# A recurrent block's side work re-dealt: high parts of the convolution and four low parts of the recurrence to GpSimd, two gate units one place later

## The chip, the cores and the metric

One core of one Trainium2 chip. The metric is the device time of one execution in microseconds; of the kernel before, three timed executions gave a median of 1838.25 us (1838.12 to 1839.89). Engines are called PE (TensorE), DVE (VectorE), ACT (ScalarE), POOL (GpSimd) and SP (SyncE, which here only issues DMAs).

## The reference, cut to what matters

The whole program is two transformer-like blocks over a sequence of 256 tokens of width 1024, all in float32. The change touches one stage of the second block, the recurrent mixer (`rglru_block`), which is passed once:

```python
def rglru_block(x, w_in, conv_w, conv_b, gate_w, gate_b, lam, w_out):
    y_br, u_br = jnp.split(x @ w_in, 2, axis=-1)
    y = jax.nn.gelu(y_br)
    u = causal_depthwise_conv(u_br, conv_w, conv_b)
    h = rg_lru(u, gate_w, gate_b, lam)
    return (y * h.astype(y.dtype)) @ w_out

def rg_lru(u, gate_w, gate_b, lam):
    ...
    gates = gates + gate_b.astype(jnp.float32)[:, None, None, :]
    rec_gate = jax.nn.sigmoid(gates[0])
    in_gate = jax.nn.sigmoid(gates[1])
    log_a = -LRU_C * rec_gate * jax.nn.softplus(-lam.astype(jnp.float32))
    a = jnp.exp(log_a)
    b = jnp.sqrt(-jnp.expm1(2.0 * log_a)) * (in_gate * uf)
    ...
    _, h = lax.associative_scan(combine, (a, b), axis=1)
    return h
```

The recurrence is 1280 channels wide, ten chunks of 128. Each of the five gate matrices is 256 x 256 for either gate, so gate block n reads the convolved chunks 2n and 2n+1.

## The kernel before

Every activation lies with its features on the 128 partitions and its 256 tokens along the free axis, in chunks of 128x256. Every product is made from pieces of the type float32r, a high part (the value rounded to that type) and a low part (the rest): high times high, high times low and low times high, three matmuls for each 128x128 piece of weights (L533 to L535). So each operand has to be split before PE can use it, and the splits are the side work of the other engines.

**Weights** come as a stream of units through a ring of four slots (`RING`). A unit of this stage is 128x1024 (512 KB); those of the output projection `rg_out` are 128x1280. SP issues the DMA of unit u into `raw` once the low part of unit u-4 has been made (L486, L496). ACT makes the high part (`split`, L1364) once the unit has landed and PE is done with unit u-4. DVE makes the low part with a subtraction of two SBUF tiles (`split`, L2042). PE waits for that low part before it begins the unit (L1200).

**The stage** is a list of 25 units, `RG_ORDER` (L87 to L90): ten `u` units (the branch that is convolved), five `gate` units and ten `y` units (the branch that passes a GELU). Before, the order was u0 to u4, gate0, u5, gate1, u6, u7, gate2, u8, u9, gate3, y0, y1, gate4, y2 to y9. All engines walk the same list, each with its own part of a unit's work, and each in the order written; SP takes its DMAs from it too.

- PE: the first three units together, then 24 matmuls for each unit. A gate unit first waits for the low parts of its two convolved chunks (`act_ready`, L1202) and for the tanhs of the gate before (`gate_tanh`, L1204), whose banks it writes.
- ACT, at a `u` unit: the high part of the convolved chunk before (`conv_hi`, L1969), then u's own copy out of PSUM with bias and scale (L1992), then `split` of the unit four places on. At a gate unit: four tanhs (L1942, L1948), `split`, then four activations of the decays (L1956, L1958). At y0 it takes the square roots of pairs 0 to 3 (L1975), at y2 the last; from y3 on the GELUs (L1981), and at y5 to y9 the high parts of the recurrence's output, `lru_hi` (L1963, 128x512, a pair of chunks at once).
- DVE, at a `u` unit: the convolution, three dependent steps (`conv`, L2801; one input in PSUM, one in SBUF), a wait for its own last step (L2807), and `split`. At a gate unit: `gated` (L2816, two steps with two SBUF inputs), `split`, and from gate1 on `one_plus_a` of the pair before (L2824). Over the `y` units and gate4: five scans (`scan`, L2837), five `lru_product` (L2843) and five low parts `lru_lo` (L2850), 128x512 each.
- POOL: ten low parts of the convolved chunks (`conv_lo`, L3026), 128x256, and four products before the scans (L3035), 128x512. Then nothing until the layer norm that follows.

The projection `rg_out` follows (`into_layer_norm`, L1222, through `project` and `abreast`). Its first two units run side by side: for each of ten chunks k PE makes six matmuls, and it waits for the low part of pair k // 2 before them. The pairs come from `lru_lo`, so the last low part gates chunks 8 and 9.

Of the kernel before, what the change touches and what calls it, by code (L numbers as in the profile page):

```python
# [19 lines left out]
F32 = mybir.dt.float32  # L20
F32R = mybir.dt.float32r
ALU = mybir.AluOpType
ACT = mybir.ActivationFunctionType
AX = mybir.AxisListType

P = 128
S = 256
# [12 lines left out]
RC = 1280 // P  # L40
# [43 lines left out]
    return out  # L84


RG_ORDER = [("u", _k) for _k in range(5)] + [("gate", 0), ("u", 5), ("gate", 1)]  # L87
for _n in range(2, RC // 2 - 1):
    RG_ORDER += [("u", 2 * _n + 2), ("u", 2 * _n + 3), ("gate", _n)]
RG_ORDER += [("y", 0), ("y", 1), ("gate", RC // 2 - 1)] + [("y", _k) for _k in range(2, RC)]  # L90

UNIT0 = starts(STREAM)
# [11 lines left out]
ACT0 = starts([("lat", 3), ("pool", 4), ("mla", 4), ("mem0", 4), ("ff1_00", 16), ("ff1_01", 16), ("na", 8),  # L104
               ("mem1", 4), ("ff1_10", 16), ("ff1_11", 16), ("fi00", FC), ("conv", RC), ("lru", RC // 2),
               ("fi01", FC), ("fi10", FC), ("dil", 8), ("fi11", FC)])
# [69 lines left out]
def build(nc, dram, out):  # L176
    ctx = ExitStack()
    with ctx:
# [10 lines left out]
        y = sb("y", [P, DC, S])  # L189
# [4 lines left out]
        act_hi, act_lo = act_both[:, :, 0, :], act_both[:, :, 1, :]  # L194
        big = sb("big", [P, 40, S])
# [6 lines left out]
        def chunks(t, k, n):  # L202
            return t[:, k:k + n, :].rearrange("p k s -> p (k s)")

        ident = con[:, CCOL["ident"]:CCOL["ident"] + P]
        ones = con[:, CCOL["ones"]:CCOL["ones"] + P]
# [151 lines left out]
        act_hi_ready = sem("act_hi_ready")  # L358
        act_ready = sem("act_ready")
# [53 lines left out]
        conv_done = sem("conv_done")  # L413
# [932 lines left out]
        def _(act):  # L1346
# [614 lines left out]
            def lru_hi(p):  # L1961
                act.wait_ge(lru_out, p + 1)
                nc.scalar.activation(act_hi[:, RC + 2 * p:RC + 2 * p + 2, :], big[:, 2 * p:2 * p + 2, :], ACT.Copy  # L1963
                                     ).then_inc(act_hi_ready, 1)

            def conv_hi(k):

                act.wait_ge(conv_done, k + 1)
                nc.scalar.activation(act_hi[:, k, :], big[:, k, :], ACT.Copy).then_inc(act_hi_ready, 1)  # L1969

            def lru_roots(first, last):

                for p in range(first, last):
# [9 lines left out]

            for n, (kind, i) in enumerate(RG_ORDER):
                u = UNIT0["rg"] + n
                if kind == "u" and i:
                    conv_hi(i - 1)
                if kind == "y" and i == 0:
                    conv_hi(RC - 1)
                act.wait_ge(unit_used, u + 1)  # L1990
                if kind == "u":
                    nc.scalar.activation(big[:, i, :], pt[:, i % 4, 0:S], ACT.Identity, bias=gain("cb", i),  # L1992
                                         scale=gain("cw", 3 * RC + i)).then_inc(conv0, 1)
                if kind == "gate":
                    gates(i)
                split(Pos(u + RING))
                if kind == "u" and i == 2:
                    nc.scalar.activation(warm, eps, ACT.Tanh)
                if kind == "gate":
                    decays(i)  # L2000
                if kind == "y" and i in (0, 2):
                    lru_roots(*((0, RC // 2 - 1) if i == 0 else (RC // 2 - 1, RC // 2)))
                if kind == "y" and i >= 3:
                    for k in {3: (0, 1), 4: (2, 3), 5: (4, 5)}.get(i, (i,)):
                        gelu(k)
                if kind == "y" and i >= 5:
                    lru_hi(i - 5)
            units("rg_out", after=ln_squares(1), hold=True)
            layer_norm(1, UNIT0["rg_out"] + 7 + RING)
            swiglu(0, 1, 2)  # L2010
# [16 lines left out]
        def _(dve):  # L2027
# [799 lines left out]
            def scan(p):  # L2827

                st = chunks(big, 20 + 2 * p, 2)
                dve.wait_ge(lru_root, p + 1)  # L2830
                dve.wait_ge(gated_wide, p + 1)
                if p == 1:
                    v.tensor_tensor(st, st, chunks(big, 2 * p, 2), ALU.mult)
                else:
                    dve.wait_ge(scan_input, (0, 2, 3, 4).index(p) + 1)
                link(v.memset(lru_a(p)[:, S:S + 1], 0.0))
                link(v.tensor_tensor_scan(chunks(big, 30 + 2 * p, 2), lru_a(p), chunks(big, 20 + 2 * p, 2), 0.0,  # L2837
                                          ALU.mult, ALU.add))

            def lru_product(p):  # L2840

                dve.wait_ge(acc_free, ACC0["rg"] + RC + 2 * p + 2)
                v.scalar_tensor_tensor(out=chunks(big, 2 * p, 2), in0=chunks(big, 30 + 2 * p, 2), scalar=0.5,  # L2843
                                       in1=chunks(big, RC + 2 * p, 2), op0=ALU.mult, op1=ALU.mult
                                       ).then_inc(lru_out, 1)

            def lru_lo(p):

                dve.wait_ge(act_hi_ready, ACT0["lru"] + p + 1)
                v.tensor_tensor(act_lo[:, RC + 2 * p:RC + 2 * p + 2, :], big[:, 2 * p:2 * p + 2, :],  # L2850
                                act_hi[:, RC + 2 * p:RC + 2 * p + 2, :].bitcast(F32), ALU.subtract).then_inc(act_ready, 1)

            for n, (kind, i) in enumerate(RG_ORDER):
                if kind == "u":
                    conv(i)
                if kind == "gate":
                    gated(i)
                split(Pos(UNIT0["rg"] + n + RING))
                if kind == "gate" and 0 < i < RC // 2 - 1:
                    one_plus_a(i - 1)  # L2860
                if kind == "y" and i in (0, 2):
                    one_plus_a(RC // 2 - 2 + i // 2)
                if kind == "gate" and i == RC // 2 - 1:
                    scan(1)
                if kind == "y" and 1 <= i <= 4:
                    scan((0, 2, 3, 4)[i - 1])
                if kind == "y" and 5 <= i <= 8:
                    lru_lo(i - 5)
                if kind == "y" and i in (4, 5, 6, 7, 9):
                    lru_product((4, 5, 6, 7, 9).index(i))  # L2870
            lru_lo(RC // 2 - 1)
            units("rg_out", before=into_y_centred(1), hold=True)
            layer_norm(1, UNIT0["rg_out"] + 7 + RING)
# [26 lines left out]
        def _(pool):  # L2900
            g_ = nc.gpsimd
# [91 lines left out]
            def norm_sums(n):  # L2993

                for k in range(1, FIRST_MEAN):
                    pool.wait_ge(acc_free, LN_ACC[n] + k + 1)
                    if k > 1:
                        pool.wait_ge(first_sum, (FIRST_MEAN - 1) * n + k - 1)
                    g_.tensor_tensor(mean_sum, y[:, 0, :] if k == 1 else mean_sum, y[:, k, :], ALU.add
                                     ).then_inc(first_sum, 1)  # L3000

                for k in range(1, DC - 1):
                    pool.wait_ge(lnsq_ready, DC * n + k + 1)
                    if k > 1:
                        pool.wait_ge(sq_sum, 6 * n + k - 1)
                    g_.tensor_tensor(spare[:, 0, :], spare[:, 0, :], spare[:, k, :], ALU.add).then_inc(sq_sum, 1)
                    if k in (4, 5):
                        if k == 5:
                            pool.wait_ge(rest_part, 2 * n + 1)
                        else:  # L3010
                            pool.wait_ge(mean_ready, n + 1)
                        pool.wait_ge(acc_free, LN_ACC[n] + k + 2)
                        g_.tensor_tensor(rest_sum, y[:, 4, :] if k == 4 else rest_sum, y[:, k + 1, :], ALU.add
                                         ).then_inc(rest_part, 1)

                pool.wait_ge(rest_copied, n + 1)
                for k in range(RECENTRED_BY_DVE[n], DC):
                    g_.tensor_tensor(y[:, k, :], y[:, k, :], ln_rest_wide, ALU.subtract).then_inc(recentred, 1)
# [3 lines left out]

            def conv_lo(k):

                pool.wait_ge(act_hi_ready, ACT0["conv"] + k + 1)
                g_.tensor_tensor(act_lo[:, k, :], big[:, k, :], act_hi[:, k, :].bitcast(F32), ALU.subtract  # L3026
                                 ).then_inc(act_ready, 1)
# [3 lines left out]
            for p in (0, 2, 3, 4):  # L3031
                st = chunks(big, 20 + 2 * p, 2)
                pool.wait_ge(lru_root, p + 1)
                pool.wait_ge(gated_wide, p + 1)
                g_.tensor_tensor(st, st, chunks(big, 2 * p, 2), ALU.mult).then_inc(scan_input, 1)  # L3035
            norm_sums(1)
            swiglu_lo(0, 1)
            norm_sums(2)
# [167 lines left out]
```

## Time and profile before

| | |
|---|---|
| median of three timed runs | 1838.25 us |
| time of the profiled execution | 1840.96 us |
| its span, from the first to the last instruction | 1839.2 us |
| mean granted TensorE clock over the span | 0.997 of full speed |
| the recurrent stage in the span | from about 975 us to 1053 us |

The span is what rows of the trace add up to. The profiled execution took 1.8 us more than its span, and 2.7 us more than the median of the timed runs. A row of a timeline gives the start, the duration, the engine and the line, what is written and read, and in brackets the idle time before it and what ended that.

### The profile page before, as it was taken

The numbers are of one execution on the slowest core, as the hardware profiler recorded it, in microseconds if no ns is written. First come the engines' busy times: TensorE is split into PE (matmuls) and PEld (weight loads), VectorE is DVE, ScalarE is ACT, GpSimd is POOL, SyncE is SP. The second block draws the span as 40 slices with busy tenths as digits, with TensorE's granted clock in tenths as the row PEclk, the third lists the DMA queues.
The fourth block names the chain that finished last, engine by engine and source line by source line (L and its number), as shares of the span: only waits on it lengthen the run. The fifth ranks groups of instructions, "written<-read, shape, count | busy, mean of one in ns | idle before, by whom it ended". The sixth has DMA issues, their size and how long they took to land.

```text
span 1839.2 us, 32710 instructions
## 1 busy us (share of the span) xinstructions
PE 1806.0 (98%) x11278; PEld 1598.8 (87%) x11278; DVE 1266.5 (69%) x1934; ACT 1161.9 (63%) x1905; POOL 447.4 (24%) x462
## 2 busy tenths in 40 slices
PE   9999999999999999999999999999999999999998
PEld 8878888898698888888889988889888888788887
DVE  7877676774876857666668867657666677667665
ACT  6476574643655737488638868844688456669853
POOL 5003330230532302011123142113011133442212
PEclk9999999999999999999999999999999999999999
DMA  7525366666443666666644546663666644336662
GB/s 271 163 64 170 115 198 190 186 192 186 127 149 99 192 190 186 192 184 187 217 156 139 187 125 209 197 208 118 205 190 199 202 157 133 115 104 208 193 217 69
DMA packets 87343, 312.15 MB, mean 170 GB/s; under 512 B 10432, under 2 KB 15680, under 8 KB 86976
## 3 DMA queue, kind: packets, MB, share of 16 engines
q1 hardware_dynamic: 86944, 309.01, 54.4%
q8 instruction: 72, 1.18, 0.3%
q10 hardware_dynamic: 288, 1.64, 0.2%
q14 instruction: 39, 0.32, 0.1%
HBM read 309.56 MB, written 1.05 MB: 169 GB/s over the span
## 4 chain that ended last, share of the span: by engine, by line
PE 88%; DVE 5%; ACT 3%; issue 2%; DMA 1%; POOL 1%; SPq 0%; ACTq 0%; DVEq 0%; POOLq 0%
PE pt L539 42%; PE pt L543 21%; PE pt L533 5%; PE pt L534 5%; PE pt L535 5%; DVE w_lo L2042 1%; PE pt L678 1%; PE pt L682 1%; PE pt L680 1%; PE pt L1235 1%; PE pt L1000 1%; DMA raw<-in_mem_k 1%; ACT w_hi L1364 1%; POOL spare L2981 1%; PE pt L1122 1%
## 5 line engine op out<-in xcount | busy, mean ns | idle before, releaser
L2042 DVE TENSOR_TENSOR w_lo<-raw,w_hi 128x1024 fp32r<-128x1024 f32 (+2 forms) x546 | 707.3, 1296 | 262.2 <-ACT w_hi L1364 253.8
L1364 ACT ACTIVATE w_hi<-raw 128x1024 fp32r<-128x1024 f32 (+2 forms) x546 | 596.4, 1094 | 369.0 <-PE pt L543 222.1
L539 PE MATMUL pt<-in_both,w_hi 128*128 128x512 f32 x1914 | 485.1, 393 | 0.9 <-DVE in_both L2764 0.5
L539 PEld LDWEIGHTS pt<-in_both,w_hi 128*128 128x128 f32 x1914 | 342.4, 189 | 61.4 <-DVE in_both L2764 0.9
L539 PE MATMUL pt<-act_both,w_hi 128*128 128x512 f32 x1480 | 374.6, 394 | 0.0
L539 PEld LDWEIGHTS pt<-act_both,w_hi 128*128 128x128 f32 x1480 | 266.0, 189 | 51.0 <-issue 2.8
L543 PEld LDWEIGHTS pt<-in_both,w_lo 128*128 128x128 f32 x1914 | 264.7, 190 | 21.2
L543 PE MATMUL pt<-in_both,w_lo 128*128 128x256 f32 x1914 | 271.0, 282 | 0.0
L2946 POOL TENSOR_TENSOR act_both<-scr,act_both 128x256 f32 x88 | 100.2, 1139 | 474.1 <-ACT act_both L1928 474.1
L543 PEld LDWEIGHTS pt<-act_both,w_lo 128*128 128x128 f32 x1480 | 202.5, 190 | 14.9
L543 PE MATMUL pt<-act_both,w_lo 128*128 128x256 f32 x1480 | 207.2, 282 | 0.0
L533 PE MATMUL pt<-in_both,w_hi 128*128 128x256 f32 x570 | 164.4, 288 | 4.9 <-DVE w_lo L2042 1.5
L534 PE MATMUL pt<-in_both,w_hi 128*128 128x256 f32 x570 | 161.2, 283 | 0.0
L535 PE MATMUL pt<-in_both,w_lo 128*128 128x256 f32 x570 | 161.1, 283 | 0.0
L2783 DVE TENSOR_TENSOR scr<-pt,scr 128x256 f32<-128x256 f32 x176 | 74.5, 423 | 100.7 <-ACT scr L1918 100.5
L533 PEld LDWEIGHTS pt<-in_both,w_hi 128*128 128x128 f32 x570 | 109.1, 191 | 8.9 <-issue 3.6
L533 PE MATMUL pt<-act_both,w_hi 128*128 128x256 f32 x368 | 106.3, 289 | 4.8 <-DVE w_lo L2042 1.3
L534 PEld LDWEIGHTS pt<-in_both,w_hi 128*128 128x128 f32 x570 | 109.3, 192 | 0.1
L535 PEld LDWEIGHTS pt<-in_both,w_lo 128*128 128x128 f32 x570 | 109.2, 192 | 0.0
L1918 ACT ACTIVATE scr<-pt 128x256 f32<-128x256 f32 x176 | 66.5, 378 | 63.1 <-PE pt L543 62.6
L2909 POOL TENSOR_TENSOR y<-x 128x256 f32<-128x256 f32 x40 | 50.4, 1260 | 227.3 <-DVE x L2102 227.3
L2937 POOL TENSOR_TENSOR act_both<-scr,act_both 128x256 f32 x64 | 53.9, 845 | 212.9 <-ACT scr L1800 212.9
(349 smaller groups left out, 2364.7 us busy)
## 6 DMA issues: line engine op xcount, KB each, us to landing
raw<-in_fi SPq DMA_DIRECT2D x176, 512.0 KB, 3.6
raw<-in_ff SPq DMA_DIRECT2D x128, 512.0 KB, 3.6
raw<-in_fo SPq DMA_DIRECT2D x64, 704.0 KB, 4.1
raw<-in_dq SPq DMA_DIRECT2D x24, 512.0 KB, 3.6
raw<-in_mq SPq DMA_DIRECT2D x16, 512.0 KB, 4.0
raw<-in_mo SPq DMA_DIRECT2D x16, 512.0 KB, 3.9
raw<-in_rg_u SPq DMA_DIRECT2D x10, 512.0 KB, 3.5
raw<-in_rg_y SPq DMA_DIRECT2D x10, 512.0 KB, 3.6
```

What stands on the lines that cost most here:

```text
L533: nc.tensor.matmul(o, lhs_hi, rhs_hi, start=start, stop=False)
L534: nc.tensor.matmul(o, lhs_hi, rhs_lo, start=False, stop=False)
L535: return nc.tensor.matmul(o, lhs_lo, rhs_hi, start=False, stop=stop)
L539: nc.tensor.matmul(pt[:, b, :], lhs_hi, both.rearrange("p t s -> p (t s)"), start=start, stop=False)
L543: return nc.tensor.matmul(pt[:, b, 0:S], lhs_lo, both[:, 0, :], start=False, stop=stop)
L1364: nc.scalar.activation(w_hi[:, u.slot(), w], raw[:, u.slot(), w], ACT.Copy).then_inc(hi_split, 1)
L1918: nc.scalar.activation((act_c if m.base % 2 else act_b)[p.base % 2], pt[:, m.base % 4, S:2 * S], ACT.Copy).then_inc(half_copied, 1)
L2042: v.tensor_tensor(w_lo[:, u.slot(), w], raw[:, u.slot(), w], w_hi[:, u.slot(), w].bitcast(F32), ALU.subtract).then_inc(lo_split, 1)
L2783: v.tensor_tensor(t, pt[:, m.base % 4, 0:S], t, ALU.add).then_inc(acc_free, 1)
L2909: g_.tensor_tensor(to[:, k, :], src[:, k, :], src[:, k, :], ALU.mult).then_inc(sq_made if k else sq_ready, 1)
L2937: g_.tensor_tensor(act_lo[:, m(), :], act_b[j % 2], act_hi[:, m(), :].bitcast(F32), ALU.subtract).then_inc(act_ready, 1)
L2946: g_.tensor_tensor(act_lo[:, m(), :], act_c[j % 2], act_hi[:, m(), :].bitcast(F32), ALU.subtract).then_inc(act_ready, 1)
```

## The change

Three edits, all in the recurrent stage. First, `conv_hi` leaves ACT; POOL makes each convolved chunk's high part, as a product of the chunk with a column of ones broadcast over 256 elements, right before its low part. Second, gate1 and gate2 come one unit later in the list (gate1 after u6, gate2 after u8; gate3 keeps its place). Third, the low parts `lru_lo` of pairs 0 to 3 leave DVE for POOL, behind POOL's four products; the high parts `lru_hi` on ACT come one `y` unit later, and on DVE the first `lru_product` stands before the last scan and no more behind it. The fifth low part stays on DVE, behind a wait for the four of POOL.

```diff
-RG_ORDER = [("u", _k) for _k in range(5)] + [("gate", 0), ("u", 5), ("gate", 1)]
-for _n in range(2, RC // 2 - 1):
-    RG_ORDER += [("u", 2 * _n + 2), ("u", 2 * _n + 3), ("gate", _n)]
+RG_ORDER = [("u", _k) for _k in range(5)]
+RG_ORDER += [("gate", 0), ("u", 5), ("u", 6), ("gate", 1), ("u", 7), ("u", 8), ("gate", 2), ("u", 9), ("gate", 3)]
 RG_ORDER += [("y", 0), ("y", 1), ("gate", RC // 2 - 1)] + [("y", _k) for _k in range(2, RC)]
...
-            def conv_hi(k):
-
-                act.wait_ge(conv_done, k + 1)
-                nc.scalar.activation(act_hi[:, k, :], big[:, k, :], ACT.Copy).then_inc(act_hi_ready, 1)
-
...
-                if kind == "u" and i:
-                    conv_hi(i - 1)
-                if kind == "y" and i == 0:
-                    conv_hi(RC - 1)
...
-                if kind == "y" and i >= 5:
-                    lru_hi(i - 5)
+                if kind == "y" and i >= 6:
+                    lru_hi(i - 6)
+            lru_hi(RC // 2 - 1)
...
+                if kind == "y" and i == 4:
+                    lru_product(0)
                 if kind == "y" and 1 <= i <= 4:
                     scan((0, 2, 3, 4)[i - 1])
-                if kind == "y" and 5 <= i <= 8:
-                    lru_lo(i - 5)
-                if kind == "y" and i in (4, 5, 6, 7, 9):
+                if kind == "y" and i in (5, 6, 7, 9):
                     lru_product((4, 5, 6, 7, 9).index(i))
+            dve.wait_ge(act_ready, ACT0["lru"] + RC // 2 - 1)
             lru_lo(RC // 2 - 1)
...
             def conv_lo(k):
 
+                pool.wait_ge(conv_done, k + 1)
+                g_.tensor_tensor(act_hi[:, k, :], big[:, k, :], ones[:, 0:1].broadcast_to([P, S]), ALU.mult).then_inc(act_hi_ready, 1)
                 pool.wait_ge(act_hi_ready, ACT0["conv"] + k + 1)
...
+            for p in range(RC // 2 - 1):
+                pool.wait_ge(act_hi_ready, ACT0["lru"] + p + 1)
+                g_.tensor_tensor(act_lo[:, RC + 2 * p:RC + 2 * p + 2, :], big[:, 2 * p:2 * p + 2, :],
+                                 act_hi[:, RC + 2 * p:RC + 2 * p + 2, :].bitcast(F32), ALU.subtract).then_inc(act_ready, 1)
```

## Rows read from the trace of the kernel before

**Rows 1.** The page, busy time of each engine over the span.

```profile
PE 1806.0 (98%) x11278; PEld 1598.8 (87%) x11278; DVE 1266.5 (69%) x1934; ACT 1161.9 (63%) x1905; POOL 447.4 (24%) x462
```

**Rows 2.** Busy time by stretch, from the first conv to the last low part.

```profile
core 0: us, PE busy (x) PEld busy (x) DVE busy (x) ACT busy (x) POOL busy (x), PEclk, DMA share, GB/s
975.67:1051.43 75.76, 70.69 (x574) 69.06 (x573) 66.06 (x91) 65.38 (x110) 18.27 (x14) 1.00 0.59 185
```

**Rows 3.** Timeline of PE in the stage, the matmuls that had to wait.

```profile
982.10 0.36 PE L533 MATMUL pt<-act_both,w_hi 128*128 128x256 f32 x1 [0.35 <-POOL act_both L3026]
...
989.12 0.35 PE L533 MATMUL pt<-act_both,w_hi 128*128 128x256 f32 x1 [1.04 <-ACT scr L1948]
...
999.15 0.36 PE L533 MATMUL pt<-act_both,w_hi 128*128 128x256 f32 x1 [1.17 <-issue]
...
1044.88 0.38 PE L533 MATMUL pt<-act_both,w_hi 128*128 128x256 f32 x1 [1.29 <-DVE w_lo L2042]
...
1051.49 0.39 PE L533 MATMUL pt<-act_both,w_hi 128*128 128x256 f32 x1 [0.95 <-DVE act_both L2850]
```

**Rows 4.** Waits of DVE, 975.6 to 1051.5 us (total us, times, longest).

```profile
DVE big L2801 <- ACT big L1992: 4.6, 4, 2.0
DVE w_lo L2042 <- ACT w_hi L1364: 3.9, 2, 2.6
DVE act_both L2850 <- ACT act_both L1963: 0.7, 1, 0.7
```

**Rows 5.** Timelines of ACT and of POOL: convolved chunks, and the square roots.

```profile
977.22 0.42 ACT L1969 ACTIVATE act_both<-big 128x256 fp32r<-128x256 f32 x1 [0.63 <-DVE big L2801]
...
977.71 1.44 POOL L3026 TENSOR_TENSOR act_both<-big,act_both 128x256 fp32r<-128x256 f32 x1 [7.82 <-ACT act_both L1969]
...
992.26 0.74 POOL L3026 TENSOR_TENSOR act_both<-big,act_both 128x256 fp32r<-128x256 f32 x1 [4.62 <-ACT act_both L1969]
...
1018.18 2.20 ACT L1975 ACTIVATE big<-big 128x512 f32<-128x512 f32 x4
```

**Rows 6.** Timeline of DVE: one u unit and what follows it, a low part.

```profile
975.67 1.51 DVE L2801 SCALAR_TENSOR_TENSOR big<-pt,par,big 128x255 f32<-128x255 f32 x3 [2.03 <-ACT big L1992]
977.33 1.23 DVE L2042 TENSOR_TENSOR w_lo<-raw,w_hi 128x1024 fp32r<-128x1024 f32 x1
978.47 1.51 DVE L2801 SCALAR_TENSOR_TENSOR big<-pt,par,big 128x255 f32<-128x255 f32 x3
...
1039.54 0.68 DVE L2850 TENSOR_TENSOR act_both<-big,act_both 128x512 fp32r<-128x512 f32 x1
1040.14 0.68 DVE L2843 SCALAR_TENSOR_TENSOR big<-big 128x512 f32<-128x512 f32 x1
```

**Rows 7.** Timelines near 20 us: POOL starts first, then DVE; and POOL after DVE.

```profile
20.02 0.73 POOL L2920 TENSOR_TENSOR y<-y 128x256 f32<-128x256 f32 x1
...
20.10 1.74 DVE L2042 TENSOR_TENSOR w_lo<-raw,w_hi 128x1024 fp32r<-128x1024 f32 x1 [0.49 <-ACT w_hi L1364]
...
1056.14 0.74 POOL L2999 TENSOR_TENSOR scr<-y 128x256 f32<-128x256 f32 x1 [23.29 <-DVE y L2724]
...
1055.64 0.41 DVE L2724 SCALAR_TENSOR_TENSOR y<-x,pt 128x256 f32<-128x256 f32 x1
```

**Rows 8.** Timelines: 128x256 steps of DVE, behind POOL and alone.

```profile
965.74 0.92 DVE L2764 SCALAR_TENSOR_TENSOR in_both<-y,par,in_both 128x256 fp32r<-128x256 f32 x1 [0.18 <-ACT in_both L1892]
...
970.49 0.47 DVE L2764 SCALAR_TENSOR_TENSOR in_both<-y,par,in_both 128x256 fp32r<-128x256 f32 x1
```

**Rows 9.** Timelines: 128x512 products of POOL and what DVE did beside them.

```profile
1020.15 1.30 POOL L3035 TENSOR_TENSOR big<-big 128x512 f32<-128x512 f32 x1
...
1030.62 2.23 POOL L3035 TENSOR_TENSOR big<-big 128x512 f32<-128x512 f32 x1 [6.88 <-DVE big L2824]
...
1030.53 1.23 DVE L2837 TENSOR_TENSOR_SCAN big<-y,big 128x512 f32<-128x512 f32 x1
...
1031.79 2.14 DVE L2042 TENSOR_TENSOR w_lo<-raw,w_hi 128x1024 fp32r<-128x1024 f32 x1
```

## The prediction, made before the change was run

> **What bounds the kernel now.** First the page: PE is busy for 98% of the span, everything else far less [rows 1]. So a change of side work can pay only where PE waits for it. The next view is the stage itself, by stretches: in the 75.76 us from the first convolution step to the last low part PE is busy for 70.7, DVE for 66.1, ACT for 65.4, POOL for 18.3 [rows 2]. Then PE's timeline: five waits there, 0.35, 1.04, 1.17, 1.29 and 0.95, in sum 4.8 us or 0.26% of the kernel [rows 3]. That is the most that the change can win. The two in the middle are gate1 and gate2, too late in ACT's tanhs or in POOL's low parts. The last two stand at the head of the output projection: PE has all its `y` units behind it and waits for DVE, first for a unit's low part, then for the recurrence's last. The end of the stage, 1051.49, is thus DVE's date, and DVE's list has to be added up rather than PE's. The waits of DVE say what that list waits for: ACT alone, 4.6 - 2.0 (the first wait lies ahead of the stretch) + 3.9 = 6.4 or 6.5 us, I take 6.4, and 0.7 for the last high part [rows 4]. POOL is nearly idle, which invites the change.
>
> A `u` unit costs DVE 2.80 us (975.67 to 978.47) [rows 6]; for PE it is 24 matmuls, some 2.88 us. DVE has 0.08 us of room in such a unit, no more.
>
> **Edit 1, high parts to POOL.** Removed: ten ACT steps of 0.42 us [rows 5], and ACT's waits for DVE's convolutions between them. Added: ten POOL steps. Alone such a step of 128x256 with two inputs takes 0.74, behind a running DVE subtraction 1.44 [rows 5]. No row has one with a single broadcast element; I take 0.74. What matters is when it starts. POOL starts 0.09 us after the DVE step that it waits for has ended (1056.05 to 1056.14) [rows 7]; DVE's own next subtraction, behind a wait for its own convolution, starts 0.15 after it (977.18 to 977.33) [rows 6]. So POOL comes first by 0.06 to 0.07. The nearest row has exactly this: POOL starts at 20.02, the same DVE subtraction at 20.10, and it takes 1.74 instead of 1.23 [rows 7, 6]. Price: 0.51 us each, ten times, 5.1 us, all on DVE's list. Bounds: 0 if DVE gets in first; 0.74 - 0.07 = 0.67 each if all of POOL's rest is lost.
>
> POOL's following low part then waits for the subtraction to end and stands at the head when DVE issues its next step. If that is a convolution step (one input in PSUM) nothing is lost: in rows 5 and 6 they overlap, the POOL step ending at 979.15 and the convolution, begun at 978.47, at its usual 1.51. At gate0 to gate3 it is `gated`, with two SBUF inputs, and such a step behind POOL took 0.92 instead of 0.47 [rows 8]: 4 x 0.45 = 1.8 us. Bounds 0 and 0.68 each (POOL ends 0.59 after the subtraction [rows 5, 6], and DVE issues 0.09 before its end).
>
> The Trainium skill (SBUF — State Buffer, the rules on the shared port) says that a DVE instruction with two SBUF inputs and a GpSimd one that reads SBUF exclude each other, that the first to issue keeps the port for its whole length, and that the other fully blocks. By that rule, the trace agrees on who waits, and the rows have the wait some 0.15 us to 0.25 us shorter than the whole rest.
>
> **Edit 2, gate1 and gate2 later.** The number of units, the DMAs of 512 KB, their order against the slots and each unit's work stay; in SP's queue a `u` load and a gate load change places, as on every engine. It takes gate1 and gate2 away from the tanhs before: 1.04 + 1.17 us of PE's waits. With DVE's list as the bound those are not on the path: I cost it at 0. Their cover is DVE's lateness; without that they would be gained.
>
> **ACT's relief.** The 6.4 us that DVE waited for ACT go entirely, as I add it up: after the change DVE's subtractions end behind each PE unit and ACT's copies are there early; the square roots, which held up the low part at 1021.36, begin some 1.5 us earlier than at 1018.18 [rows 5] (y0 ends on PE near 1013.9; a split and a table load of 1.3 us come first), while DVE comes there near 1023. -6.4 us. Bounds: -6.4 and -3.8, if the wait before that one (2.6, rows 4) stayed.
>
> **The products of POOL.** They are not touched, but they meet a DVE that no longer idles. Alone one takes 1.30; behind a DVE scan 2.23, and the DVE subtraction after it 2.14 instead of 1.23, 0.91 lost [rows 9]. Two of the four, those of pairs 0 and 2, fell into DVE's idle time and now fall between `gated`, the subtractions and `one_plus_a`: 2 x 0.92 = +1.8 us (bounds 0 and 1.18 each, POOL's 1.09 past the scan's end and 0.09).
>
> **Edit 3, four low parts to POOL.** Removed from DVE: 4 x 0.60 (1039.54 to 1040.14) [rows 6]. Added: four POOL steps of 128x512, each begun behind a DVE step with two SBUF inputs in a list without gaps, so each costs DVE what the product in rows 9 cost, 0.92. 4 x (0.92 - 0.60) = +1.3 us (bounds -2.4 and +2.3). The later `lru_hi` and the earlier first product cost nothing: the waits for pair 4, 0.7 before [rows 4], stay as they are.
>
> **Sum.** 5.1 + 1.8 + 1.8 + 1.3 - 6.4 = +3.6 us on DVE's list, and on the date at which PE gets the last low part: about 1055 instead of 1051.43. PE itself reaches the projection near 1045.5, later than before by 2.6, since it waits for subtractions from the y6 unit on. Behind the stage nothing catches up, PE is the bound there. Against the profiled execution that is 1839.2 + 3.6 of span, 1844.6 with what lies around it; this execution stood 2.7 above the median, so I put the sum on the median: 1838.25 + 3.6 = **1841.9 us**.
>
> With the Trainium skill's rule to the letter (same page and section), all of each rest blocked, the sum would be 10 x 0.67 + 4 x 0.68 + 2 x 1.18 + 4 x 0.58 - 6.4 = +7.7, that is 1846.
>
> **Rivals.** *A, DVE gets the port first.* The margin is 0.07 us. Then the subtractions keep 1.23 and the 5.1 falls away; POOL's high and low parts both come behind them and meet `gated` twice, +1.8. Sum +0.3: 1838.5 us. For it: the margin is small. Against it: the pair at 20.02 and 20.10. *B, the other side: DVE loses nothing to speak of.* POOL's steps slip into gaps, DVE sheds 2.4 us of low parts and 6.4 of waits and stays ahead of PE; then edit 2 and the late dates pay, up to 4.8 us [rows 3]: 1834 us with all but a rest of it. It decides where POOL's takings stay below the 6.4 + 2.4 us that DVE is freed of, less the some 4 us by which it has to come earlier: below about 4 us against my 5.1 + 1.8 + 1.8 + 3.7 = 12.4. Against it is every pair of rows 7 to 9. *C, dearer collisions*, at the upper bounds of the rows, or a broadcast product that takes POOL longer than 0.74: +5 to +8, 1843 to 1846 us. *D, the change does not do what it says*, ACT's waits not shrinking because another date holds it: +2.6 on the sum, 1844.5; part of C below.
>
> **How the numbers follow.** Chances: my sum 0.60, A 0.14, B 0.12, C with D 0.14. A measurement of this kernel tells about 0.2% (3.7 us) from no change, so the bound of slower is 1841.9, right at my forecast. Of the 0.60 half falls on either side, 0.30 slower and 0.30 the same. With C slower is 0.44; with A the same is 0.43, a little off for its fast edge; B and that edge make faster 0.13. The range has to leave out most of B and the far end of C: 1836.0 to 1845.5. Within it the sum's own range is 1840 to 1844.
>
> **What would show it.** Right: DVE's L2042 in the ten `u` units near 1.74 instead of 1.23; POOL's new product at 0.74, started 0.1 us after a convolution; DVE without idle times over 0.3 us from 976 to about 1050; `gated` once near 0.8; PE's waits at gate1 and gate2 gone and new ones at y7, y9 and in the projection, with the last low part near 1055. Wrong: L2042 still at 1.23 (A), DVE idle before its splits while PE goes through without a wait (B), or POOL's product well over 0.74 when alone (C).

## The result, and the profile after

The changed kernel takes 1843.42 us (median of 15 runs, 1841.25 to 1845.49), the kernel before 1839.46 us (15 runs in all). The ratio is 1.0023, with a 95% interval of 1.0017 to 1.0030: slower by about 4 us. The forecast was 3.6 us slower, at 1841.9 us, in a range of 1836.0 to 1845.5.

The spans of the two profiled executions differ by 1.0 us only, 1839.2 and 1840.2. They don't measure the change: the changed kernel's execution enters the stage 3.05 us earlier (first convolution step at 972.62 instead of 975.67), for a reason that lies far ahead of it (last section). So the measure of all that follows is the **stage length**, from the start of the first convolution step to the end of the last low part of the recurrence, in each kernel's own trace. Both its ends are steps of DVE; that the whole kernel follows it is shown by the ratios in the table of the experiments. Before it was 75.76 us. Here are the busy times of the changed kernel by stretch, the stretch being that stage:

```profile
core 0: us, PE busy (x) PEld busy (x) DVE busy (x) ACT busy (x) POOL busy (x), PEclk, DMA share, GB/s
972.62:1051.68 79.06, 71.47 (x574) 69.25 (x573) 75.69 (x87) 62.13 (x100) 37.24 (x28) 1.00 0.57 178
```

Against [rows 2]: the stage is 3.30 us longer. DVE is busy for 75.7 us instead of 66.1 although it has four instructions less; POOL for 37.2 instead of 18.3; ACT for 3.3 less. What DVE still waits for (total us, times, longest):

```profile
DVE big L2792 <- ACT big L1982: 2.0, 1, 2.0
DVE act_both L2841 <- ACT act_both L1962: 0.8, 1, 0.8
DVE w_lo L2033 <- ACT w_hi L1363: 0.2, 1, 0.2
DVE w_lo L2033 <- DVE big L2792: 0.2, 1, 0.2
```

The 2.0 lies ahead of the first convolution, as before; the 6.4 us of waits for ACT [rows 4] are gone. In their place stand longer instructions. The timeline of DVE and then that of POOL, first units (start, duration):

```profile
972.62 1.52 DVE L2792 SCALAR_TENSOR_TENSOR big<-pt,par,big 128x255 f32<-128x255 f32 x3 [2.04 <-ACT big L1982]
974.29 1.63 DVE L2033 TENSOR_TENSOR w_lo<-raw,w_hi 128x1024 fp32r<-128x1024 f32 x1
975.84 1.50 DVE L2792 SCALAR_TENSOR_TENSOR big<-pt,par,big 128x255 f32<-128x255 f32 x3
```

```profile
974.22 0.61 POOL L3018 TENSOR_TENSOR act_both<-big,con 128x256 fp32r<-128x256 f32 x1 [7.37 <-DVE big L2792]
974.91 1.60 POOL L3020 TENSOR_TENSOR act_both<-big,act_both 128x256 fp32r<-128x256 f32 x1
```

The convolution ends at 974.14. POOL starts the high part at 974.22, DVE its subtraction at 974.29, 0.07 later, and this takes 1.63 instead of 1.23 [rows 6]. So it is in all ten `u` units. POOL's low part is held in its turn: it ends at 976.51, 0.59 after the subtraction. The other places, still DVE's timeline and then three rows of POOL's:

```profile
988.64 1.28 DVE L2807 SCALAR_TENSOR_TENSOR big<-scr,big 128x256 f32<-128x256 f32 x2
...
1015.22 1.78 DVE L2815 SCALAR_TENSOR_TENSOR big<-y,big 128x512 f32<-128x512 f32 x1
...
1036.78 2.14 DVE L2033 TENSOR_TENSOR w_lo<-raw,w_hi 128x1024 fp32r<-128x1024 f32 x1
1038.84 0.68 DVE L2834 SCALAR_TENSOR_TENSOR big<-big 128x512 f32<-128x512 f32 x1
1039.45 1.48 DVE L2033 TENSOR_TENSOR w_lo<-raw,w_hi 128x1280 fp32r<-128x1280 f32 x1
1040.85 1.78 DVE L2834 SCALAR_TENSOR_TENSOR big<-big 128x512 f32<-128x512 f32 x1
```

```profile
1014.88 1.57 POOL L3029 TENSOR_TENSOR big<-big 128x512 f32<-128x512 f32 x1 [1.34 <-ACT big L1969]
1036.21 1.63 POOL L3032 TENSOR_TENSOR act_both<-big,act_both 128x512 fp32r<-128x512 f32 x1 [4.97 <-ACT act_both L1962]
1040.27 1.81 POOL L3032 TENSOR_TENSOR act_both<-big,act_both 128x512 fp32r<-128x512 f32 x1 [2.43 <-ACT act_both L1962]
```

The first of DVE's is `gated` (two steps, 0.75 before), the second `one_plus_a` (0.68 before, and so once more at 1018.06), the rest is the tail, where POOL's low parts of the recurrence take 0.91 to 1.10 us each out of DVE's list.

The size of these losses follows from the rows: a DVE step that is held loses what is left of POOL's step when it starts, less 0.12 to 0.15 us. At 974.29, 0.54 us of POOL's high part are left and 0.40 are lost; at 1015.22, 1.23 us of POOL's product and 1.10; at 1036.78, 1.06 us and 0.91; at 1040.85, 1.23 us and 1.10. The pair at 20.10 [rows 7] fits too (0.65 and 0.51). A shorter DVE step of another form, at 136.23 in the kernel before, lost 0.36 of 0.55, so the difference is not the same everywhere.

And what PE waits for at the end:

```profile
1032.37 0.39 PE L532 MATMUL pt<-in_both,w_hi 128*128 128x256 f32 x1 [0.92 <-DVE w_lo L2033]
...
1038.98 0.39 PE L532 MATMUL pt<-in_both,w_hi 128*128 128x256 f32 x1 [0.59 <-DVE w_lo L2033]
...
1044.08 0.39 PE L532 MATMUL pt<-act_both,w_hi 128*128 128x256 f32 x1 [1.61 <-DVE w_lo L2033]
...
1051.74 0.39 PE L532 MATMUL pt<-act_both,w_hi 128*128 128x256 f32 x1 [1.72 <-DVE act_both L2841]
```

PE is held up by DVE at y7, y9 and twice in the projection, where in [rows 3] only the last two stood. ([rows 3] leave out a sixth wait of the kernel before, 0.32 us for DVE at 978.61; its waits there are 5.1 us in sum, not 4.8.)

### The profile page after: what moved, and what is told of

It reads as the page before. It is cut to its first block, busy times and chain, and to the rows that moved or that the text cites. A ratio compares the mean times of both kernels' runs of the same rounds, so it can differ in the third digit from the quotient of the medians.

```text
span 1840.2 us, 32711 instructions
## 1 busy us (share of the span) xinstructions
PE 1804.7 (98%) x11278; PEld 1597.8 (87%) x11278; DVE 1276.1 (69%) x1930; ACT 1158.5 (63%) x1895; POOL 467.1 (25%) x476
## 3 DMA queue, kind: packets, MB, share of 16 engines
q8 instruction: 72, 1.18, 0.3%
## 4 chain that ended last, share of the span: by engine, by line
PE 86%; DVE 6%; ACT 3%; issue 2%; POOL 1%; DMA 1%; SPq 0%; DVEq 0%; ACTq 0%; POOLq 0%
PE pt L538 42%; PE pt L542 21%; PE pt L532 4%; PE pt L533 4%; PE pt L534 4%; DVE w_lo L2033 2%; PE pt L677 1%; PE pt L681 1%; PE pt L679 1%; PE pt L1234 1%; ACT w_hi L1363 1%; PE pt L999 1%; POOL spare L2973 1%; PE pt L1121 1%; PE pt L1171 1%
```

## The experiments

The theory: DVE's list sets the end of the stage, and a POOL instruction that reads SBUF and starts first holds back DVE's instructions with two SBUF inputs. The rivals: the relief of ACT and DVE is real and the loss comes from elsewhere (POOL's slowness, PE's waits at the gates, an interaction of the edits). All results in one table; "ratio" is to the kernel before, run on the same chip. A stage length is read from one execution each; e1 and e10, which differ only in edit 2, agree to 0.02 us.

| kernel | stage us | against 75.76 | ratio (95% interval) |
|---|---|---|---|
| changed kernel | 79.06 | +3.30 | 1.0023 (1.0017 to 1.0030) |
| e1, edit 1 alone | 77.21 | +1.45 | 1.0014 (1.0005 to 1.0023) |
| e2, edit 2 alone | 75.14 | -0.62 | 1.0001 (0.9992 to 1.0010) |
| e3, edit 3 alone | 77.90 | +2.14 | 1.0016 (1.0007 to 1.0025) |
| e4, POOL behind DVE | 76.83 | +1.07 | 1.0011 (1.0002 to 1.0020) |
| e5, high part by memset | 75.12 | -0.64 | one run, 1842.29 us |
| e6, e4 without edit 3 | 74.93 | -0.83 | 0.9995 (0.9986 to 1.0004) |
| e7, and the products on DVE | 74.03 | -1.73 | 0.9989 (0.9980 to 0.9998) |
| e8, four high parts on ACT | 74.62 | -1.14 | 0.9998 (0.9989 to 1.0007) |
| e9, e7 with the last product first | 73.43 | -2.33 | 0.9983 (0.9974 to 0.9992) |
| e10, changed kernel without edit 3 | 77.23 | +1.47 | one run, 1840.36 us |

The stage length stands for the kernel's time: for all nine kernels with a ratio, the difference in the third column, divided by 1839 us, lies within the interval of the ratio. The two kernels with a single run are judged by the stage alone.

**e1, edit 1 alone.** Only the `conv_hi` part of the diff.

> Edit 1 alone: high parts of the convolution on GpSimd, everything else as before. Theory (GpSimd's reads hold VectorE's port): measured from the first convolution step to the end of the last low part (75.8 us before, 79.1 after the whole change), the ten weight subtractions cost 1.63 instead of 1.23 (+4.0), the four gated pairs 1.28 instead of 0.76 (+2.1), two one_plus_a steps 1.78 instead of 0.68 (+2.2), ScalarE's 6.4 us of waits go: 77.7 us, and the kernel is 1.9 us slower than before. Rival (edit 1 is a pure relief of ScalarE, the loss comes from the low parts): 73 to 75 us, the kernel 1 to 3 us faster.

Measured 77.21 us, 0.14% slower. All ten subtractions took 1.62 or 1.63, the four `gated` pairs 0.95 or 0.96 and 0.41, two `one_plus_a` 1.79 and 1.77, and of the 6.4 us of waits for ACT 0.2 were left. The rival is out: taking ten steps off ACT lengthened the stage.

**e2, edit 2 alone.** Only the new `RG_ORDER`.

> Edit 2 alone: gate1 and gate2 one unit later. Theory (the end of the stage is the date of VectorE's list): TensorE's waits of 1.04 and 1.17 us at gate1 and gate2 vanish, but the stretch from the first convolution step to the last low part stays within 1 us of 75.8; the kernel 0 to 1 us faster. Rival (the waits of TensorE there are on the path): 73.6 us and 2.2 us faster.

Measured 75.14 us, the time the same. The length is as the theory has it, and the waits of PE at gate1 and gate2 are gone; but they came back elsewhere. The waits of PE in that kernel are

```profile
PE pt L532 <- DVE w_lo L2041: 1.6, 2, 1.3
PE pt L532 <- issue: 1.2, 1, 1.2
PE pt L532 <- DVE act_both L2849: 1.0, 1, 1.0
PE pt L532 <- ACT scr L1947: 0.8, 1, 0.8
PE pt L532 <- POOL act_both L3025: 0.4, 1, 0.4
```

and two of them, in PE's timeline, are

```profile
1006.97 0.36 PE L532 MATMUL pt<-act_both,w_hi 128*128 128x256 f32 x1 [0.79 <-ACT scr L1947]
1017.00 0.35 PE L532 MATMUL pt<-act_both,w_hi 128*128 128x256 f32 x1 [1.16 <-issue]
```

These are 30.5 and 40.5 us into the stage. Counted in units of 2.88 us from gate0, which begins 6.4 us into it, they are gate3, which waits for the tanhs of gate2, and gate4. The second has no releaser in the trace, but POOL's low part of the last convolved chunk ends 0.1 us before it (1016.90). With `conv_hi` on ACT, its list stays late and the waits move on. Only 0.6 us of DVE's waits for ACT went, and that is the 0.62 us of the stage.

**e3, edit 3 alone.**

> Edit 3 alone: four low parts of the recurrence on GpSimd. Theory (port): VectorE sheds 4 x 0.60 us and loses 0.92 to 1.10 us to each of the four GpSimd steps, sum +1.7: 77.5 us from the first convolution step to the last low part, the kernel 1.7 us slower. Rival (the low parts are a relief for VectorE): 73.4 us and 2.4 us faster.

Measured 77.90 us, 0.16% slower; 0.4 us more than expected. Its tail, DVE and then POOL:

```profile
1036.90 2.38 DVE L2043 TENSOR_TENSOR w_lo<-raw,w_hi 128x1024 fp32r<-128x1024 f32 x1
1039.21 0.68 DVE L2844 SCALAR_TENSOR_TENSOR big<-big 128x512 f32<-128x512 f32 x1
1039.81 1.48 DVE L2043 TENSOR_TENSOR w_lo<-raw,w_hi 128x1280 fp32r<-128x1280 f32 x1
1041.21 1.78 DVE L2844 SCALAR_TENSOR_TENSOR big<-big 128x512 f32<-128x512 f32 x1
```

```profile
1036.89 1.31 POOL L3040 TENSOR_TENSOR act_both<-big,act_both 128x512 fp32r<-128x512 f32 x1 [5.53 <-ACT act_both L1963]
1040.63 1.81 POOL L3040 TENSOR_TENSOR act_both<-big,act_both 128x512 fp32r<-128x512 f32 x1 [2.42 <-ACT act_both L1963]
```

The first pair is the dearest form: POOL starts 0.01 us ahead, and DVE loses 2.38 - 1.23 = 1.15 us. The second is the usual one: POOL is behind a running subtraction, is let in at its end, and holds DVE's product for 1.78 - 0.68 = 1.10 us. Each low part had cost DVE 0.60 [rows 6].

**e4, POOL behind DVE.** The whole change and one wait more:

```diff
+                pool.wait_ge(lo_split, UNIT0["rg"] + RG_ORDER.index(("u", k)) + RING + 1)
                 pool.wait_ge(conv_done, k + 1)
```

> The whole change, but GpSimd waits before each high part for VectorE's subtraction of that unit to be over. The work is the same and each high and low part comes later. Theory (who starts first holds the port): the ten subtractions fall back from 1.63 to 1.23 us (-4.0), since only a convolution step, with one input in PSUM, runs beside GpSimd; the gated pairs lose up to 0.5 us more, as they now meet two GpSimd steps (+2): 77 us from the first convolution step to the last low part instead of 79.1, the kernel 2 us faster than the whole change. Rival (GpSimd's steps are late or slow in themselves): later high parts only hurt, 80 us or more.

Measured 76.83 us, 2.2 less than the changed kernel for a wait more. DVE, then POOL, one unit:

```profile
977.57 1.23 DVE L2033 TENSOR_TENSOR w_lo<-raw,w_hi 128x1024 fp32r<-128x1024 f32 x1
978.72 1.51 DVE L2792 SCALAR_TENSOR_TENSOR big<-pt,par,big 128x255 f32<-128x255 f32 x3
980.38 1.23 DVE L2033 TENSOR_TENSOR w_lo<-raw,w_hi 128x1024 fp32r<-128x1024 f32 x1 [0.15 <-DVE big L2792]
```

```profile
978.88 0.61 POOL L3019 TENSOR_TENSOR act_both<-big,con 128x256 fp32r<-128x256 f32 x1 [8.74 <-DVE w_lo L2033]
979.57 0.74 POOL L3021 TENSOR_TENSOR act_both<-big,act_both 128x256 fp32r<-128x256 f32 x1
```

Both POOL steps now run beside a convolution, which has one input in PSUM, and neither engine is lengthened. Right ahead of each gate they meet `gated` and the subtraction instead (0.84 for 0.42 and 1.76 for 1.23), which is why not the whole 4.0 us came back.

**e5, the high part by a memset.** The product became `g_.memset(act_hi[:, k, :].bitcast(F32), 0.0)`; the high part of the convolved chunks is left out of the computation.

> The whole change, but GpSimd fills the high part with zeros by a memset instead of making it from the chunk: it writes SBUF and reads nothing there, and so the high part of the convolved chunks is left out of the result. It starts at the same moment, before VectorE's subtraction. Theory (a GpSimd step holds back VectorE's two-input steps by its reads): the ten subtractions fall back from 1.63 to 1.23 us, and the stretch from the first convolution step to the last low part from 79.1 to 75 or 76 us. Rival (any GpSimd step that touches SBUF, or one that merely starts first, holds VectorE back): 1.5 us or more for each subtraction, 78 to 79 us.

Measured 75.12 us. DVE, then POOL:

```profile
978.44 1.23 DVE L2033 TENSOR_TENSOR w_lo<-raw,w_hi 128x1024 fp32r<-128x1024 f32 x1
```

```profile
978.35 0.32 POOL L3018 MEMSET act_both<- 128x256 f32 x1 [7.35 <-DVE big L2792]
978.75 1.51 POOL L3020 TENSOR_TENSOR act_both<-big,act_both 128x256 fp32r<-128x256 f32 x1
```

POOL is first here too, by 0.09 us, still runs when DVE starts, and costs it nothing: all ten subtractions take 1.22 or 1.23. The stage is 3.94 us shorter (79.06 to 75.12); the other collisions stayed nearly as they were, `gated` at 0.96 and 0.41 among them.

The test is a weaker one for the reads than it was meant to be. The memset takes 0.32 us where the product took 0.61, so only 0.23 us of it are left when DVE starts, and by the rule of the losses a step that reads would have cost some 0.09 us there. The rival's 1.5 us for each subtraction was thus never to be expected, and most of the 4.0 us came back because the step is shorter. What the memset itself shows is the rest: 0.00 instead of 0.09, ten times over. A longer step that only writes was not tried.

**e6, e4 without edit 3.**

> As e4_pool_behind, and edit 3 undone: the four low parts of the recurrence are back on VectorE. Theory (prices add up along VectorE's list): 76.8 less the 2.1 that edit 3 cost alone, 74.7 us from the first convolution step to the last low part, the kernel about 1 us faster than before. Rival (another engine has become the bound): no less than 76 us.

Measured 74.93 us, the time the same as before. The price of edit 3 is 1.9 us here and 1.8 between the changed kernel and e10.

**e7, POOL's products on DVE as well.**

```diff
-                if p == 1:
-                    v.tensor_tensor(st, st, chunks(big, 2 * p, 2), ALU.mult)
-                else:
-                    dve.wait_ge(scan_input, (0, 2, 3, 4).index(p) + 1)
+                v.tensor_tensor(st, st, chunks(big, 2 * p, 2), ALU.mult)
...
-            for p in (0, 2, 3, 4):
-                ...
-                g_.tensor_tensor(st, st, chunks(big, 2 * p, 2), ALU.mult).then_inc(scan_input, 1)
```

> As e6_behind_lo_dve, and the four products ahead of the scans are on VectorE too. Theory: they cost VectorE 4 x 0.63 us and give back four collisions (2.31 instead of 1.22, 1.79 instead of 0.68, 2.19 instead of 1.22, 2.15 instead of 1.22; 4.1 us together): 1.5 us less, 73.1 us, the kernel 2 to 3 us faster than before. Rival (handing work to an idle engine is always a relief for the busy one): 76 us or more.

Measured 74.03 us and a ratio of 0.9989: faster than before, with work taken back from the idle engine. It is 0.9 us less than e6 and not 1.5, for DVE came early enough to wait for ACT again. DVE's timeline of e6 and then of e7 at that place:

```profile
1016.17 1.79 DVE L2814 SCALAR_TENSOR_TENSOR big<-y,big 128x512 f32<-128x512 f32 x1
1017.88 2.31 DVE L2032 TENSOR_TENSOR w_lo<-raw,w_hi 128x1024 fp32r<-128x1024 f32 x1
```

```profile
1015.13 0.68 DVE L2814 SCALAR_TENSOR_TENSOR big<-y,big 128x512 f32<-128x512 f32 x1
1016.52 1.23 DVE L2032 TENSOR_TENSOR w_lo<-raw,w_hi 128x1024 fp32r<-128x1024 f32 x1 [0.70 <-ACT w_hi L1363]
```

**e8, four high parts on ACT.** As e7, but the chunks 4, 6, 8 and 9, those right ahead of gate0 to gate3, get their high part from ACT behind the gate's tanhs and split.

> As e7_products_dve, but the high parts of the four chunks that come right before a gate unit are on ScalarE again, after its four tanhs. Theory: each gate0 to gate3 then meets one GpSimd step instead of two, -0.42 us each: 71.5 us if ScalarE has the room, and the kernel 3 to 4 us faster than before. Rival (ScalarE's wait for VectorE's convolution comes back): 73 us or more, as ScalarE's list is late again.

A miss: 74.62 us. The collisions got fewer (DVE is busy 1.6 us less than in e7), but one old wait of 2.6 us is back in full, in the waits of DVE:

```profile
DVE w_lo L2037 <- ACT w_hi L1363: 2.9, 2, 2.6
```

That is the rival's result, over 73 us, but only half its reason. In this trace ACT has no wait for a convolution; its list is longer by four high parts, and its square roots begin 40.9 us into the stage instead of 40.3 in e7. The subtraction behind them is later by the same 0.6 us as the stage, and what DVE saved it spent waiting there.

**e9, the last product ahead of the subtraction.** As e7, with `lru_product(4)` before the `split` of y9.

> As e7_products_dve, and VectorE makes the last product of the recurrence before the subtraction of that unit instead of behind it, so that ScalarE's last high part runs beside the subtraction. Theory (the end of the stage is the date of VectorE's list): its 0.70 us of waiting for ScalarE goes, 73.3 us from the first convolution step to the last low part, the kernel 2.5 to 3.5 us faster than before. Rival (the stage has another bound by now, TensorE or the weights): 74 us as in e7.

Measured 73.43 us and 0.9983 (0.9974 to 0.9992). The 0.70 us of wait for ACT's last high part is gone; the stage gave 0.60 of it. This kernel is faster than the kernel before and the changed one.

**e10, the changed kernel without edit 3.**

> The whole change without edit 3: the four low parts back on VectorE. Theory (the edits' prices add up): 79.1 less the 2.1 that edit 3 cost alone, 76.9 us from the first convolution step to the last low part. Rival (the edits work on each other): under 76.3 or over 77.5 us.

Measured 77.23 us, so the prices add up: 77.23 is e1 to within 0.02 (edit 2 gives nothing once `conv_hi` is off ACT), and edit 3 costs 1.83 on top. Edit 2's 0.62 us and edit 1's relief are one and the same gain, the waits of DVE for ACT, and can be had once.

## Why the prediction was right, point by point

- *The end of the stage is DVE's date.* Right. The stage as measured here is DVE's list by its definition; that the kernel's time moves with it is shown by the nine ratios. In e2 two waits of PE moved to other gates and the time stayed the same.
- *High parts to POOL, 5.1 us.* The order and its margin (0.07 us) were right, the size a little too high: 10 x 0.40 = 4.0. The term mis-sized was POOL's step; a product with one broadcast element takes 0.61, where the nearest row with two full inputs had 0.74 [rows 5]. So 0.54 us of it instead of some 0.65 were left when DVE started. Rival A, that DVE gets in first, has no case among the ten; e4 shows what it would have been worth.
- *`gated` behind POOL, 1.8 us.* 4 x 0.53 = 2.1.
- *POOL's products, 1.8 us.* Two `one_plus_a` of 1.78 for 0.68, 2.2.
- *Low parts of the recurrence, +1.3 us.* Four collisions of 0.91, 1.10, 1.10 and 1.10 less 2.4 shed, 1.8. The nearest pair had given 0.91 [rows 9], behind a scan. There DVE's next step starts 0.03 us after the scan's end (1036.78 against 1035.52 + 1.23 in the changed kernel), elsewhere 0.08 before its forerunner's (1040.85 against 1039.45 + 1.48), and so it meets 1.23 us of POOL's step instead of 1.06.
- *ACT's relief, -6.4 us.* Right, all of it.
- *Edit 2 at nothing.* Right in the changed kernel: e1 has the stage of e10. The reason given, waits of PE off the path, held; but by edit 2 alone they don't vanish from the stage, they move from gate1 and gate2 to gate3 and gate4 (e2).
- *Sum.* 4.0 + 2.1 + 2.2 + 1.8 - 6.4 = 3.7 against 3.30 by the trace. A DVE instruction behind a wait also loses the 0.08 or 0.09 us by which a ready one starts before its forerunner ends (975.84 against 974.29 + 1.63); five waits fewer give some 0.4 back, which the sum left out. That last step is worked out from rows and not tried. The sum missed its terms by -1.1, +0.3, +0.4, +0.5 and -0.4 and is off by 0.3: the mechanism and the signs were right, the closeness of the total is luck.
- *Where PE would wait.* y7, y9 and the projection, as forecast; 0.74 us at u4 and at gate0 each, 0.76 at gate3 and 0.48 at gate4 were not named among the signs.
- *Rival B,* that DVE loses nothing to speak of and up to 4.8 us are won (5.1 with the sixth wait), fell at e1 and e3. What it hoped for exists in part: e9 keeps POOL's reads away from most of DVE's two-input steps and is 0.17% faster.
- *Rival C.* Its bounds were dearer than what was measured in every term, least so at `one_plus_a` and in the tail, 1.10 for a bound of 1.18.

The rule of the Trainium skill (SBUF — State Buffer, Who interferes with whom) named in the prediction agrees in who waits for whom, and e5 agrees with its other half, that a GpSimd instruction which only writes does not contend, by a margin of 0.09 us. Its full blocking is a little too much: in the rows above DVE lost 0.12 to 0.15 us less than was left of POOL's step (0.54 left and 0.40 lost at 974.29).

## What to carry to other kernels

An idle GpSimd is not a free place for elementwise work beside a dense VectorE: each of its instructions that reads SBUF takes most of its own length out of VectorE's list (0.40 us of 0.61, 0.91 to 1.10 of 1.30) wherever VectorE's next instruction has two SBUF inputs, so a step that costs VectorE 0.60 us itself is dearer handed over (1.10). Let GpSimd start behind the two-input instruction and inside one that reads PSUM, if need be by a wait more, and take back what can't be placed so. And find the engine whose list sets the end of a stage before counting the waits of the others: here edits 1 and 3 each took work from a busier engine, and each made the stage longer.

## What the runs showed of the hardware that was not expected

The granted TensorE clock drops to its lower level (1.2 GHz) for single short spells, in some executions and not in others of the same stretch, ahead of all that was changed. Two stretches, of the kernel before and then of the changed one (the granted clock is the third number from the end):

```profile
82.00:88.00 6.00, 6.00 (x22) 4.83 (x22) 2.90 (x7) 1.86 (x4) 0.00 (x0) 0.72 0.30 91
470.00:477.00 7.00, 7.00 (x33) 5.00 (x31) 4.69 (x9) 2.72 (x10) 3.98 (x8) 0.76 0.34 106
```

```profile
82.00:88.00 6.00, 6.00 (x31) 5.04 (x31) 4.22 (x9) 2.09 (x4) 0.00 (x0) 1.00 0.28 87
470.00:477.00 7.00, 6.95 (x38) 5.00 (x34) 6.42 (x16) 2.83 (x10) 3.65 (x8) 1.00 0.58 152
```

A clock of 0.72 over 6 us is 3.4 us at half speed, 1.7 us lost. PE had no gap ahead of the first: its matmuls of 128x512 follow each other every 0.23 us just before 80 us and every 0.43 from 83.4 on, with twenty small ones of 32x32 between; the changed kernel's execution has the same small ones at the same place and did not fall. Of the twelve profiled executions four had no such spell ahead of the stage and began it between 971.4 and 972.6 us (changed kernel, e1, e8, e9), four had one (e3, e6, e7, e10; 973.1 to 974.2), and four two (before, e2, e4, e5; 975.7 to 976.8): some 2 us for each. That is more than half of what was to be measured, so one execution's span could not have decided this case; the stage's own length could, with the clock at 1.00 throughout it in all twelve. What starts a spell was not tried.
